# Moving one half of a low-part split from the first to the second unit of an expert's loop on VectorE

### What does this kernel compute?

```python
def moe_swiglu(h, w_router, wg, wu, wd):
    b, s, d = h.shape
    t = h.reshape(b * s, d)
    logits = (t @ w_router).astype(jnp.float32)
    top_v, top_i = lax.top_k(logits, TOP_K)
    gates = jax.nn.softmax(top_v, axis=-1)
    combine = jnp.sum(jax.nn.one_hot(top_i, N_EXPERTS, dtype=jnp.float32) * gates[..., None], axis=1)
    out = jnp.zeros_like(t)
    for e in range(N_EXPERTS):
        out = out + combine[:, e:e + 1].astype(t.dtype) * swiglu(t, wg[e], wu[e], wd[e])
    return out.reshape(b, s, d)
```

### What does the change do?

In the loop over an expert's units on VectorE, the two halves of `rows_low_half` were both issued in unit 0, behind the weight splits of unit 1. Now half 0 is issued there, and half 1 in unit 1, behind the weight splits of unit 2. What TensorE and ScalarE issue, and what they wait for, stays as it was.

```diff
@@ -2236,9 +2236,8 @@
                         expert_low(it, u + 1, m)
                     elif ahead:
                         expert_low(it + 1, 0, m)
-                    if u == 0:
-                        for b in range(2):
-                            rows_low_half(it, b, m)
+                    if u < 2:
+                        rows_low_half(it, u, m)
                     if u < NGU:
                         dve.wait_ge(m["silu"], it * NGU + u + 1)
                         dve.tensor_tensor(sg[0:CAP, u % 2, :], bank[u % 2][0:CAP, S:2 * S], sg[0:CAP, u % 2, :],
```

### What does the profiler show before the change?

The page is one execution under the profiler, slowest core; times in us unless marked ns, Lnnn a source line. Parts: engine busy times, 40 slices in busy tenths (PEclk is TensorE's granted clock), DMA queues, the critical chain, the costliest instruction groups (busy, mean ns, idle before and its releaser), DMA issues.

```text
span 2384.6 us, 39695 instructions
## 1 busy us (share of the span) xinstructions
PE 2341.5 (98%) x14994; PEld 2125.4 (89%) x14994; DVE 1949.3 (82%) x2674; ACT 1522.7 (64%) x2078; POOL 0.8 (0%) x6
## 2 busy tenths in 40 slices
PE   8999999999999999999999999999999999999998
PEld 7999999899978888888888888887999999999998
DVE  6756877986689999999998989897887877886664
ACT  5655443545477887878787878786645554645552
POOL 0000000000000000000000000000000000000000
PEclk9999999999999999999999999999999999999999
DMA  9443779546579898999999999997323658323440
GB/s 378 154 165 142 283 289 350 236 158 267 203 260 375 336 373 338 371 345 362 347 362 346 364 351 360 358 354 306 142 106 142 247 220 329 143 107 141 181 156 19
DMA packets 88271, 623.67 MB, mean 262 GB/s; under 512 B 9764, under 2 KB 11464, under 8 KB 13384
## 3 DMA queue, kind: packets, MB, share of 16 engines
q1 hardware_dynamic: 87600, 621.26, 68.3%
q10 hardware_dynamic: 536, 0.53, 0.1%
HBM read 620.70 MB, written 1.05 MB: 261 GB/s over the span
## 4 chain that ended last, share of the span: by engine, by line
PE 90%; DVE 7%; ACT 2%; issue 1%; DMA 0%; SPq 0%; DVEq 0%; ACTq 0%
PE bank L654 14%; PE bank L656 14%; PE bank L655 14%; PE bank L674 10%; PE bank L678 10%; PE bank L675 10%; PE bank L875 3%; PE bank L874 3%; PE bank L872 3%; DVE ring_r L1745 2%; PE bank L1076 1%; PE bank L1087 1%; PE bank L1244 1%; DVE ring L1730 1%; PE bank L983 1%
## 5 line engine op out<-in xcount | busy, mean ns | idle before, releaser
L1745 DVE TENSOR_TENSOR ring_r<-ring,ring_r 128x1024 fp32r<-128x1024 f32 x402 | 489.5, 1222 | 182.0 <-ACT ring_r L1321 181.5
L1321 ACT ACTIVATE ring_r<-ring 128x1024 fp32r<-128x1024 f32 x402 | 423.0, 1055 | 299.6 <-PE bank L678 134.2
L674 PE MATMUL bank<-XH,ring_r 128*128 128x256 f32 x2000 | 493.0, 284 | 1.9 <-DVE ring_r L1745 1.9
L675 PE MATMUL bank<-XH,ring_r 128*128 128x256 f32 x2000 | 490.5, 283 | 0.0
L2213 DVE TENSOR_TENSOR ring_r<-ring,Z_r 128x1024 fp32r<-128x1024 f32 x336 | 408.4, 1224 | 34.8
L2213 DVE TENSOR_TENSOR ring_r<-ring,mhat_r 128x1024 fp32r<-128x1024 f32 x336 | 402.6, 1221 | 29.9 <-ACT mhat_r L1575 20.5
L1575 ACT ACTIVATE Z_r<-ring 128x1024 fp32r<-128x1024 f32 x336 | 356.7, 1062 | 92.0 <-PE bank L656 91.1
L1575 ACT ACTIVATE mhat_r<-ring 128x1024 fp32r<-128x1024 f32 x336 | 355.6, 1063 | 82.8 <-PE bank L656 81.0
L674 PEld LDWEIGHTS bank<-XH,ring_r 128*128 128x128 f32 x2000 | 383.7, 192 | 3.2 <-DVE ring_r L1745 2.7
L675 PEld LDWEIGHTS bank<-XH,ring_r 128*128 128x128 f32 x2000 | 383.8, 192 | 0.1
L655 PE MATMUL bank<-ring_r,xn_r 128*128 128x512 f32 x896 | 350.2, 391 | 0.0
(11 more groups left out here) (358 smaller groups left out, 3727.9 us busy)
## 6 DMA issues: line engine op xcount, KB each, us to landing
ring<-in_experts SPq DMA_DIRECT2D x336, 1024.0 KB, 6.9
ring<-in_stream SPq DMA_DIRECT2D x245, 1024.0 KB, 7.2
ring<-in_stream SPq DMA_DIRECT2D x8, 512.0 KB, 6.1
xT<-in_xT SPq DMA_DIRECT2D x2, 512.0 KB, 4.6
mhat<-in_memT SPq DMA_DIRECT2D x1, 1024.0 KB, 16.4
swap<-in_early SPq DMA_DIRECT2D x1, 1024.0 KB, 18.3
swap<-in_late SPq DMA_DIRECT2D x1, 1024.0 KB, 10.2
out_T<-xn SPq DMA_DIRECT2D x8, 128.0 KB, 2.0
```

The source lines that it names most:

```text
L674: pe.matmul(dst, hi[:, a], x_hi(kb), start=(n == 0), stop=False)
L675: pe.matmul(dst, lo[:, a], x_hi(kb), start=False, stop=False)
L1321: act.activation(wh(Q), raw(Q), ACT.Copy).then_inc(sems["whi"], 1)
L1745: dve.tensor_tensor(raw(Q, ring_r), raw(Q), wh(Q).bitcast(F32), ALU.subtract).then_inc(sems["wlo"], 1)
```

### How fast was the old version?

| | |
|---|---|
| time, median of 3 runs | 2386.44 us (2386.21 to 2387.98) |
| profiled execution | 2386.44 us, span 2384.6 us |
| TensorE matmul (PE) busy | 2341.5 us (98%) |
| VectorE (DVE) busy | 1949.3 us (82%) |
| ScalarE (ACT) busy | 1522.7 us (64%) |
| chain of waits, by engine | PE 90%, DVE 7%, ACT 2%, issue 1%, DMA 0% |

### What did the forecast say?

The prediction took TensorE to bound the expert loop, without slack. Waits at the scatter of 26 us plus 6 us for the lowered clock made 32 us, giving 2418 us, range 2408 to 2428.

### What happened to the run time?

Run time went up by 1.8%.

| | before | after |
|---|---|---|
| median, us | 2387.21 (2386.21 to 2388.31) | 2429.36 (2426.56 to 2432.09) |
| profiled execution, us | 2386.44, span 2384.6 | 2423.91, span 2422.0 |
| granted TensorE clock, mean of the profiled span | 0.993 | 0.990 |

The change makes the kernel slower by 42 us, a ratio of 1.0176 (95% interval 1.0158 to 1.0194). The profiled execution is the quickest of the five of the changed kernel; the median is that of the four others, which had a mean granted clock of 0.987 to 0.989.

What follows compares the result with a forecast made beforehand.

Steps and rivals of the forecast that it cites:

- That TensorE alone counts in the expert loop, with no slack to win a wait back: Expert loop: TensorE is busy throughout one expert's 124.24 us, VectorE 114.89 and ScalarE 100.44, so waits are not won back.
- That the scatter's products need both halves: TensorE's scatter: its products need both halves of the low part, ready before at about 1294.6, ahead of its start at 1295.97.
- That the half ends where the last split ended before: VectorE: the 0.74 us second half queues behind the last weight split and ends at about 1299.5, at best 1299.0.
- A wait of 3.0 to 3.5 us in each of eight experts, 26 us: TensorE at the scatter: stands 3.0 to 3.5 us per expert, 24 to 28 us over eight, entered as 26.
- The clock, 11 us if every wait lowers it, of which half was counted, 6 us: TensorE after each new wait: clock about 0.57 for 3 us, losing about 1.4 us; 11 us if always, half counted.
- The strongest way to no loss, that VectorE's earlier release removes as much waiting as the scatter adds: VectorE's later units, freed 0.74 us earlier, offset the scatter's wait; time stays near 2386 us; same 0.04, faster 0.02.

### Why the prediction had the cause right and the time too low

The main cause of the 42 us: TensorE, which has no slack in the expert loop, is made to wait at each expert's scatter for a half of the low part that VectorE now computes behind four weight splits of the next unit, and in six of the eight experts of the profiled execution its granted clock falls to the lower level after that wait. With the scatter moved one unit later and VectorE's order left as changed, the time was back at 2387.75 us against 2386.91 before. With the wait left in but filled by matmuls that nobody reads, 27.75 us were left and no expert showed a low clock. So about 28 us are the delay, and the other 14.4 us, a difference of medians that is good to about 6 us, the clock.

- **That TensorE alone counts in the expert loop, with no slack to win a wait back: right.** The scatters of successive experts lay 123.95 us apart before and 127.77 us after where the clock stayed up; the pause came through in full. VectorE and ScalarE stood 2.6 and 5.7 us once, behind it, and no wait of TensorE followed from that.
- **That the scatter's products need both halves: not so, only their wait asks for both.** By the kernel's code the scatter in unit 1 works on groups 0 and 1, columns 0 to 511, which are half 0; half 1 is first read by the scatter in unit 2. Half 0 was done at 804.75 us in the second expert, before TensorE came to the scatter, and the scatter in unit 2 started at 818.79 us, 8.5 us after half 1 was done. So the count in the wait held TensorE, and not the data. To let unit 1 wait for half 0 alone should take the wait away; no run shows it. The forecast of the time does not hang on this, as the change leaves the wait as it is.
- **That the half ends where the last split ended before: right.** Before, that split ended 3.55 us after the scatter's start; now the half ends at 810.29 us, 3.56 us after the scatter could have started (806.73, if 0.14 us behind the start of the products ahead of it, as before). VectorE takes its instructions in program order, and the half started at 809.54 us, as the fourth split left the engine. The Trainium skill's page "TensorE: Matmul & The Clock Gate", section "Architectural detail: the array is 16× 32×32, not 1× 128×128", calls VectorE's queue strictly first in, first out; this order in the trace agrees.
- **A wait of 3.0 to 3.5 us in each of eight experts, 26 us: a little low.** The trace records waits of 3.03 to 3.56 us, 27.8 us in all; from scatter to scatter a wait cost 3.82 us, since the idle time is counted only from the end of the last products (806.96 us in the second expert), 0.23 us after the scatter could have started. With the wait filled, 27.75 us were measured. That is less than eight times 3.82 us; in the profiled executions the part behind the wait at the end of the last expert was 3.6 us shorter with it than before (724.3 against 727.9 us).
- **The clock, 11 us if every wait lowers it, of which half was counted, 6 us: the step that failed.** It was mis-sized in two ways. The price of a low stretch was put at 1.4 us from one pause at the end of the last expert, by a clock of 0.57 that is the mean of windows with some time at the upper level in them; it is 1.61 us between scatters (129.38 less 127.77 us). And half of the waits was too few: six of eight lowered the clock in the profiled execution, 9.7 us, and the timed ones, with a mean granted clock of 0.987 to 0.989 against its 0.990, took 2.7 to 8.2 us longer still. Measured by filling the waits, in medians, the term is 14.4 us, 8.4 us more than was counted, of the 10 us by which the cost was forecast too low. By that term the forecast of 2418 us with a range up to 2428 us was passed at 2429.36 us. That it was passed is in part the luck of the draw: the profiled execution, with two waits that left the clock up, took 2423.91 us.
- **The strongest way to no loss, that VectorE's earlier release removes as much waiting as the scatter adds: did not happen.** The trace of the kernel before has no such waits of TensorE from scatter to scatter; with half 1 put ahead of the splits in unit 1, where no wait arises, the kernel took 2387.86 us, as before.

The wait follows the number of splits ahead of the half: with two in place of four the longest was 1.3 us in place of 3.6, the kernel took 2397.99 us, 11 us above the one before, and the clock stayed up in every expert. So this change is paid for in two kinds of coin, and here the second was asked for after most of the waits of 3.0 to 3.6 us and after none of at most 1.3 us. The Trainium skill's page "TensorE: Matmul & The Clock Gate", section "Loop structure matters more than you think", lets the loop nest decide whether matmuls stay at the upper clock, a long wait within the loop taking it away; the trace agrees where the 3.56 us waits lowered it, and shows besides that one of the same length did not.

Still open is where the timed executions lost more than the profiled one, which alone has a trace. The two waits that left the clock up in it would add 3.2 us at 1.61 us each, and the slowest timed execution took 8.2 us more, so at that price some of it has to lie elsewhere. For the same reason the 14.4 us are no pure price of these waits: they exceed 8 times 1.61 us by 1.5 us, and without the profiled execution in the median of the filled kernel (2416.09 us in place of 2414.66) they are 13.0 us.

### What carries over to other kernels?

Before an instruction is moved back in an engine's program order, look at who waits for its result and what stands ahead of it in the new place: here 0.74 us of work moved behind 4.5 us of splits cost 42 us, because the engine that waits had no slack. Read also what the products behind a wait need: here the wait counted two halves where they read one. Count a wait on TensorE with its delay and, where it is as long as these, with a stretch of matmuls at half the clock behind it, which came after six of eight here. Where such a wait can't be removed, products that nobody reads can keep the clock up: they gave back 14.4 of 42 us here; doing other needed work first gave back all.

### What did the hardware show that was not expected?

The clock fell not in the pause but after it: in the second expert the scatter restarted at 810.52 us and ran at the full rate, and the products slowed only from 811.8 us on; in the six experts where it fell, it did so 0.2 to 1.4 us after the restart. These windows of the changed kernel show the level, 0.50 of 2.4 GHz, that is 1.2 GHz, and its end:

```profile
811.50:812.00 0.50, 0.50 (x4) 0.46 (x4) 0.50 (x2) 0.00 (x0) 0.00 (x0) 0.89 1.05 442
812.00:815.00 3.00, 3.00 (x8) 2.33 (x8) 0.59 (x1) 0.90 (x1) 0.00 (x0) 0.50 0.54 229
815.00:818.00 3.00, 3.00 (x14) 2.41 (x14) 2.02 (x2) 1.73 (x3) 0.00 (x0) 0.95 0.00 0
```

So the clock within the wait alone does not show it. In the kernel before, behind the last expert, it was otherwise: there the clock had fallen some 0.3 us ahead of the restart at 1656.65 us.

Nor did the length of a pause decide. 3.56 us lowered the clock in the second expert and not in the third, and 3.03 us lowered it in the first and 3.39 us not in the last. At the end of the last expert TensorE waits in both kernels: 3.28 us lowered the clock before, 3.12 us did not after, and the part behind that wait took 724.4 us after against 727.9 us before. A price taken from one pause is the price of one draw.
